# Prefix of a recurrent branch on 8 Trainium2 cores: from "all channels of half 0, then all of half 1" to "four channel groups of both halves, then the other four"

## The edit

Steps 0 to 15 are put in another order: groups 0 to 3 on the first tile of the prefix, groups 0 to 3 on its second tile, then groups 4 to 7 on the first and on the second. `chan(g)` gives a step's channel group, `second(g)` says whether it reads the second tile, and `last_step(g)` gives the step whose carried state it takes over. `lru_block(g)` is the weight block: steps 0 to 15 now name four blocks, where they named eight (each of the four twice), and a block stays in its slot from its first to its last use (block 0 over steps 0 to 5, block 1 over 2 to 7, block 2 over 8 to 13, block 3 over 10 to 15). The second tile of the prefix is read from step 4 instead of 8, and its four loads are issued together ahead of block K0; the first load of the memory tokens stands behind them instead of ahead of the third recurrent block. The sub-steps K, the gates, all arithmetic and the tables of sub-steps stay as they are.

```diff
--- before.py
+++ after.py
@@ -48,6 +48,29 @@
 
 G0 = (0, 24)
 NSTEP = (24, 8)
+
+
+
+
+def chan(g):
+    return g % 4 + 4 * (g // 8) if g < 16 else g % 8
+
+
+def second(g):
+    return g < 16 and g // 4 % 2 == 1
+
+
+def last_step(g):
+
+    if g < 16:
+        return g - 4 if second(g) else None
+    if g < 24:
+        return chan(g) + 4 + 4 * (chan(g) // 4)
+    return g - 8
+
+
+def lru_block(g):
+    return chan(g) // 2 if g < 16 else g // 2
 
 
 def mixer_ops(p):
@@ -307,8 +330,9 @@
         ORDER = []
         for _p in range(NPASS):
             for f in mixer_ops(_p):
-                if f[0] == "P" and f[1] % 2 == 0:
-                    ORDER.append(("lru", f[1] // 2))
+                if f[0] == "P":
+                    if ("lru", lru_block(f[1])) not in ORDER:
+                        ORDER.append(("lru", lru_block(f[1])))
                 elif f[0] == "K":
                     ORDER.append(("kv", f[1]))
                 elif f[0] in ("H", "U") and f[1] % 2 == 0:
@@ -322,9 +346,9 @@
 
         LAST_USE = {name: 1000 + n for n, name in enumerate(ORDER)}
         for _p in range(NPASS):
-            _first = LAST_USE["lru", G0[_p] // 2] if _p == 0 else LAST_USE["gate", 1, 0]
+            _first = LAST_USE["lru", 0] if _p == 0 else LAST_USE["gate", 1, 0]
             for _n, f in enumerate(mixer_ops(_p)):
-                _k = {"P": ("lru", f[1] // 2), "K": ("kv", f[1]), "H": ("gate", _p, f[1] // 2),
+                _k = {"P": ("lru", lru_block(f[1])) if f[0] == "P" else None, "K": ("kv", f[1]), "H": ("gate", _p, f[1] // 2),
                       "U": ("pool", _p, f[1] // 2)}.get(f[0])
                 if _k is not None:
                     LAST_USE[_k] = _first + _n / 1000.0
@@ -366,7 +390,7 @@
 
             k = name[0]
             if k == "lru":
-                return m_lru.at(2 * name[1] + 1)
+                return m_lru.at({0: 5, 1: 7, 2: 13, 3: 15}.get(name[1], 2 * name[1] + 1))
             if k == "kv":
                 return m_kv.at("end", name[1])
             if k == "gate":
@@ -384,7 +408,7 @@
             return m_ff2.at(name[1], name[2], name[3], 7)
 
 
-        X1P_AT = {("kv", 1): (0, 1), ("lru", 3): (2,), ("kv", 2): (3,)}
+        X1P_AT = {("kv", 0): (0, 1, 2, 3)}
         XM_AT = {("kv", 5): 0, ("kv", 7): 1, ("kv", 9): 2, ("kv", 11): 3}
 
         X1_AT = {("ff2", 0, 3, 2, 1): 0, ("ff2", 0, 3, 3, 0): 1, ("ff2", 0, 3, 3, 1): 2,
@@ -393,7 +417,7 @@
         BANKS = {}
 
         def xsrc(g):
-            return Hv if g < 8 else Xv if g < 16 else Dv if g < 24 else Xv
+            return (Xv if second(g) else Hv) if g < 16 else Dv if g < 24 else Xv
 
 
 
@@ -451,7 +475,7 @@
                 return ins
 
             def proj_in(g, b):
-                name = ("lru", g // 2)
+                name = ("lru", lru_block(g))
                 s = slot(SLOT[name])
                 if g % 2 == 0:
                     ring_wait(name)
@@ -465,7 +489,7 @@
                 def pre(k):
                     if g == 0 and k % 4 == 0:
                         e.wait_ge(*d_x0[k // 4].at("x"))
-                    if g == 8 and k % 4 == 0:
+                    if g == 4 and k % 4 == 0:
                         e.wait_ge(*d_x1[k // 4].at("x"))
                 wide(b, lambda k: s[:, k * 256 + o:k * 256 + o + 128], lambda k: src[:, k, :], KC, pre).then_inc(
                     *m_lru.up(g))
@@ -478,7 +502,7 @@
                 for b, wt, w in ((banks[0], wa, "a"), (banks[1], wx, "x")):
                     take2(b)
                     BANKS["ga", w, g] = b
-                    wide(b, lambda k: wt[:, g % 8, :], lambda k: Bq[g % 2][:, :], 1).then_inc(*m_ga.up(w, g))
+                    wide(b, lambda k: wt[:, chan(g), :], lambda k: Bq[g % 2][:, :], 1).then_inc(*m_ga.up(w, g))
                     hold(b, 2, a_tanh, w, g)
 
             def kv(i, banks):
@@ -743,7 +767,7 @@
             act(dp[:, P_L:P_L + 8], dp[:, P_E:P_E + 8], AF.Ln, bias=1.0).then_inc(*a_par.up("l"))
 
             def tanhs(g):
-                j, ti = g % 8, g % 2
+                j, ti = chan(g), g % 2
                 if g == 0:
                     e.wait_ge(*v_par.at("dp"))
                 if g >= 2:
@@ -957,10 +981,10 @@
             e.wait_ge(*v_keep.at("u0"))
 
             def conv(g):
-                j, ui, xi = g % 8, g % 2, g % 2
+                j, ui, xi = chan(g), g % 2, g % 2
                 cw = C_CONVW + 4 * j
-                if g >= 8:
-                    e.wait_ge(*v_keep.at(g - 8))
+                if last_step(g) is not None:
+                    e.wait_ge(*v_keep.at(last_step(g)))
                 if g == 24:
                     for t in (0, 1, 5):
                         e.wait_ge(*d_ot[t].at(0))
@@ -983,12 +1007,12 @@
                 e.tensor_copy(out=Bq[g % 2][:, :], in_=xc).then_inc(*v_conv.up("cast", g))
 
             def scan(g):
-                j, ti, xi = g % 8, g % 2, g % 2
+                j, ti, xi = chan(g), g % 2, g % 2
                 ta, xc = sv(OTA, ti, 0, T), sv(OXC, xi, 0, T)
                 e.wait_ge(*a_tanh.at("x", g))
                 stt(xc, sv(OTI, ti, 0, T), 1.0, xc, ALU.add, ALU.mult).then_inc(*v_b.up("ix", g))
                 e.wait_ge(*a_sqrt.at(g))
-                if g < 8:
+                if last_step(g) is None:
                     e.memset(sv(OTA, ti, 0, 1), 1.0).then_inc(*v_rst.up(g))
                     e.wait_ge(*v_rst.at(g))
                 elif 16 <= g < 24:
@@ -998,8 +1022,8 @@
                 e.wait_ge(*v_b.at("ix", g))
                 stt(xc, xc, 0.5, ta, ALU.mult, ALU.mult).then_inc(*v_b.up("b", g))
                 e.wait_ge(*v_b.at("b", g))
-                if g >= 8:
-                    e.wait_ge(*v_car.at(g - 8))
+                if last_step(g) is not None:
+                    e.wait_ge(*v_car.at(last_step(g)))
                 if g == 16:
                     e.wait_ge(*v_car.at("flag"))
                 e.tensor_tensor_scan(out=ta, data0=sv(OA, ti, 0, T), data1=xc, initial=car_h[:, j:j + 1],
@@ -1186,10 +1210,10 @@
             load(wx[:], w_x.rearrange("h i j -> i h j"), d_wg, "x")
             for name in ORDER[1:]:
 
-                if name == ("lru", 2):
-                    load(AB[:, 20544:24640], memk, d_mem, 0)
                 for q in X1P_AT.get(name, ()):
                     load(X[:, q * 4096:(q + 1) * 4096], xpk[1][:, q * 4096:(q + 1) * 4096], d_x1[q], "x")
+                if name == ("kv", 0):
+                    load(AB[:, 20544:24640], memk, d_mem, 0)
                 if name in XM_AT:
                     q = XM_AT[name]
                     load(RG[:, 16384 + q * 4096:20480 + q * 4096], xk[0][:, q * 4096:(q + 1) * 4096], d_xm,
```

## The computation

```python
def hybrid_mixer(x, ...):                       # x (4, 4096, 2048)
    proj = x @ w_in                             # -> pool | lru | gate, 1024 each
    y_pool = multiscale_pool(u_pool, w_pool, b_pool, pool_scale)
    h = rg_lru(causal_depthwise_conv(u_lru, conv_w, conv_b), w_a, b_a, w_x, b_x, lam)
    y_lru = h * jax.nn.gelu(u_gate)
    return jnp.concatenate([y_pool, y_lru], axis=-1) @ w_out

def rg_lru(x, w_a, b_a, w_x, b_x, lam):         # per head of 128 channels
    r = sigmoid(xh @ w_a + b_a); i = sigmoid(xh @ w_x + b_x)
    log_a = -LRU_C * r * softplus(-lam)
    a = exp(log_a); mult = sqrt(-expm1(2 * log_a)); mult = 1 at token 0
    h_t = a_t * h_(t-1) + mult_t * (i * x)_t    # scan over the tokens
```

## Where the time went without the edit

| | |
|---|---|
| median of 3 runs | 3025.48 us |
| lowest, highest | 3012.55, 3345.36 us |
| profiled execution | 3041.91 us, slowest core's span 3040.4 us |
| spans of all cores in it | 2986.3 to 3040.4 us, granted clock 0.978 to 0.985 |
| TensorE busy over the span | 2855.7 us (94%) |
| VectorE, ScalarE busy | 1072.9 us (35%), 806.5 us (27%) |
| chain that ended last, by engine | PE 77%, DMA 13%, DVE 5%, issue 3% |
| its share of `RG<-wall` (weight blocks) and `H<-xpk` (prefix tile) | 5% and 1% |
| loads of weight blocks | 208 of 1024 KB, median 10.0 us from issue to landing |

### Profiler output for the unedited kernel

One profiled execution on the slowest core, in us unless ns is written; L12 is line 12 of the kernel. 1 busy time (PEld: TensorE's weight loads), 2 busy tenths in 40 slices (PEclk: granted clock), 3 DMA queues, 4 the chain that ended last, 5 costly groups with the idle time before them and its releaser, 6 DMA issues.

```text
span 3040.4 us, 34142 instructions; the slowest of 8 cores (2986.3 to 3040.4 us)
## 1 busy us (share of the span) xinstructions
PE 2855.7 (94%) x13504; PEld 1319.5 (43%) x13504; DVE 1072.9 (35%) x1335; ACT 806.5 (27%) x1026; POOL 176.1 (6%) x266
## 2 busy tenths in 40 slices
PE   5788998699899999999999999998999999999997
PEld 2444444244344444444444444443444444444443
DVE  3755357184901101101005588658201001011025
ACT  3566455012230020120120165121410210210213
POOL 1000000000000000000000000000000000000005
PEclk9999999899999999999999999999999999999998
DMA  9999887947563444434446645577543533434432
GB/s 158 167 168 143 135 146 131 233 103 156 97 125 68 85 83 70 83 70 70 83 82 140 167 72 136 145 146 132 103 84 71 96 71 68 85 70 83 82 57 111
DMA packets 133708, 332.66 MB, mean 109 GB/s; under 512 B 91568, under 2 KB 92848, under 8 KB 97968
## 3 DMA queue, kind: packets, MB, share of 16 engines
q0 software_dynamic: 38112, 254.89, 47.3%
q1 hardware_dynamic: 95440, 75.59, 9.8%
HBM read 522.40 MB, written 25.17 MB: 180 GB/s over the span
## 4 chain that ended last, share of the span: by engine, by line
PE 77%; DMA 13%; DVE 5%; issue 3%; ACT 1%; SPq 0%; POOLq 0%; DVEq 0%; POOL 0%; ACTq 0%
PE pd L602 33%; PE pd L680 29%; PE pd L449 12%; DMA RG<-wall 5%; DVE A L939 4%; DMA X<-B 2%; DMA A<-xtok 2%; DMA H<-xpk 1%; DMA H<-H 1%; PE pd L497 1%; DMA v_s<-X 1%; PE pd L621 1%; PE pd L516 1%; PE pd L511 1%; DVE st L1080 1%
## 5 line engine op out<-in xcount | busy, mean ns | idle before, releaser
L602 PE MATMUL pd<-RG,H 128*128 128x512 bf16 x5440 | 1185.6, 381 | 36.0 <-DVE A L939 36.0
L680 PE MATMUL pd<-X,RG 128*128 128x512 bf16 x4096 | 889.7, 380 | 19.0 <-DMA X<-B 19.0
L602 PEld LDWEIGHTS pd<-RG,H 128*128 128x128 bf16 x5440 | 533.5, 98 | 686.2 <-issue 51.7
L680 PEld LDWEIGHTS pd<-X,RG 128*128 128x128 bf16 x4096 | 401.7, 98 | 506.1 <-issue 25.9
L942 DVE TENSOR_TENSOR A<-A,pd 128x512 f32<-128x512 f32 x192 | 131.6, 686 | 1094.0 <-PE pd L602 1093.8
L738 ACT ACTIVATE pd<-pd 128x1024 f32<-128x1024 f32 (+1 forms) x152 | 132.9, 874 | 1254.9 <-PE pd L680 1254.9
L939 DVE SCALAR_TENSOR_TENSOR A<-A,pd 128x512 f32<-128x512 f32 x192 | 130.4, 679 | 451.8 <-PE pd L602 374.1
L1179 POOL DMA_DIRECT2D RG<-wall x208 | 110.5, 533 | 2532.3 <-PE pd L602 1009.6
L449 PE MATMUL pd<-X,RG 128*128 128x512 bf16 x1024 | 225.8, 381 | 4.4 <-DMA RG<-wall 3.9
L449 PE MATMUL pd<-RG 128*128 128x512 bf16 x768 | 171.3, 383 | 9.3 <-DMA RG<-wall 8.1
L738 ACT ACTIVATE H<-pd 128x1024 bf16<-128x1024 f32 (+1 forms) x168 | 151.6, 902 | 35.1 <-PE pd L449 21.0
(11 more groups left out here) (82 smaller groups left out, 1187.7 us busy)
## 6 DMA issues: line engine op xcount, KB each, us to landing
RG<-wall POOLq DMA_DIRECT2D x208, 1024.0 KB, 10.0
A<-xtok SPq DMA_DIRECT2D x16, 1024.0 KB, 6.9
RG<-lnp SPq DMA_DIRECT2D x12, 1024.0 KB, 8.6
RG<-m_s POOLq DMA_DIRECT2D x8, 1024.0 KB, 6.9
RG<-v_s POOLq DMA_DIRECT2D x8, 1024.0 KB, 12.7
out_tok<-A SPq DMA_DIRECT2D x8, 1024.0 KB, 5.1
out_tok<-A SPq DMA_DIRECT2D x16, 512.0 KB, 2.6
H<-xpk POOLq DMA_DIRECT2D x4, 1024.0 KB, 25.7
```

Source lines behind the costliest of these rows:

```text
L602: ins = e.matmul(bank(b), lhsT=lhs(n), rhs=rhs, start=(n == 0), stop=(n == nk_each * len(blocks) - 1))
L680: ins = e.matmul(bank(b), lhsT=s[:, k * 256 + o:k * 256 + o + 128], rhs=Xv[:, k, half * 512:(half + 1) * 512], start=(k == 0), stop=(k == ...
```

## Timing with the edit

Faster: a run takes 0.68% less time than it did.

| | before | changed |
|---|---|---|
| median | 3025.7 us | 3006.9 us |
| ratio, 95% interval | | 0.9932, 0.9916 to 0.9949 |
| profiled execution, span | 3041.91, 3040.4 us | 2999.85, 2998.3 us |
| step 16 starts, mean of the 8 cores | 256.3 us | 232.8 us |
| first matmul of the output projection, mean of the cores | 532.2 us | 506.2 us |

The ratio is 20.6 us of 3025.7 us, with an interval of 15 to 25 us; it leaves out the slow executions, in which the cores of a die show a lower granted clock, while the medians take all 18 of each kernel. The changed kernel is faster by a little. On the same cores step 16 starts 23.5 us earlier, and the output projection 26.0 us earlier: all of the gain has been made before step 16, and it is kept.

A forecast was written before the change was run, and what follows sets the result against it. Transfers were taken to bound the first 300 us. Four fewer loads give 27.5 us, less 5 us taken off, net about 23 us from 3019 us (2996); predicted 2997 us, 8 times in 10 between 2982 and 3016 us.

The forecast's parts named there:

- The saving lies on the path: Behind step 16: TensorE's work is full and simply starts earlier, so all 27.5 us of the four loads count.
- The price of a load: Before step 16: 258.20 us over some 37.5 loads of 1024 KB, 6.9 us each; four fewer give 27.5 us.
- The 5 us taken off: Steps 8 to 15: two slots left for K blocks leave queue gaps, TensorE and VectorE near limits; 5 us less gain.
- The second prefix tile: Step 4: tile needed at about 80 us, landing at about 75 us, so at most a few us given back.
- The way to the other side: K blocks with two slots: 10 us per K instead of 8, 25 to 35 us more over twelve, ending about 3030 us.
- the starting point: Whole kernel before the change: 3019 us, mean of the two lower timings 3012.55 and 3025.48 us.

## Looking back

### Why the prediction was nearly right, and which two terms were not

The prediction gave 2997 us, with 2982 to 3016 us as its range, from 23 us less; the median is 3006.9 us, and the ratio 0.9932 is 20.6 us less (15 to 25). The mechanism came out as forecast, but part of the closeness is luck: at the start of step 16, the first step on the core's own tokens, the terms were 27.5 us for four loads less 5 us, and what was measured fits 25.5 us less 2 us, so an error of 2 us and one of 3 us nearly cancel.

**The cause of the gain.** Four weight loads of 1024 KB fewer, in the first 250 us where the transfers were the limit. Before the change the DMA share (how full the DMA queues were) was 1.00 over the first 230 us, as the mean of the cores. With four such loads put back, which nobody reads, and everything else as in the changed kernel, the ratio went back to 0.9987 (0.9962 to 1.0011) and step 16 of the mixer started at 263.1 us, where the changed kernel has 232.8 to 235.4. With the new order of steps but eight loads and no block kept, the ratio was 0.9998 (0.9973 to 1.0023). So the order of the steps by itself gave nothing (with the reservation that every core then waited 4.6 to 6.9 us for the second prefix tile in step 4); what it does is to make four of the loads unnecessary. With the new order, no block kept and the four repeated loads cut to a sixteenth, the gain came back almost whole: ratio 0.9938 (0.9906 to 0.9970).

**The saving lies on the path and is kept.** The prediction said that TensorE is full behind step 16 and that all of its work would simply start earlier. Right: step 16 starts 23.5 us earlier as the mean of the cores (23.3 in a second pair of traces), the output projection 26.0 us (21.6), and the time falls by 20.6 us (21.5 there, from the ratio 0.9929).

**The price of a load was too high.** The prediction divided 258.20 us by 37.5 loads, 6.9 us each. But by then 42.5 MB had moved on that core, the bytes of 40.5 such loads, with 3.2 MB of stores and small transfers of the second queue among them. By the rate of the stretch, a load is 1.05 MB at 164.6 GB/s, which is 6.4 us, and four are 25.5 us instead of 27.5. The run with four unread loads put back does not decide between the two prices: step 16 came 27.7 us later than in the changed kernel's trace of another chip, with later loads held up three times on the way.

**The 5 us taken off were too much.** The prediction gave two reasons for them together: two kept blocks leave only two slots for the blocks that fold the attention's weights (K blocks), which leaves gaps in the queue, and TensorE and VectorE come nearer to their own limits. The gap is there, but earlier than in the steps 8 to 15 that it named: the queue share at 75 to 100 us, as the mean of the cores, is 0.87 where it was 1.02, because no load is issued on the slowest core between 10.4 and 89.6 us, when step 5 releases the first kept block. It costs nothing that could be measured: with a fifth slot for the K blocks up to K9 the queue was full there (1.01), the ratio was 0.9929, the same as the changed kernel's 0.9929 on the same chip, and step 16 started at 236.3 against 235.4 us; with no block kept and the four repeated loads cut to a sixteenth it was 238.3 us. Whether a further slot would help in steps 12 to 15, no run tests. The second reason holds for TensorE: at 200 to 225 us the queue share is 0.87 too, and TensorE is busy 25.00 of 25 us at a granted clock of 1.00, so with a tenth of the transfers gone TensorE itself is now the limit in part of the stretch. The extra slot only moved the idle queue time there (0.79 as the mean of the cores, against 0.88 without it). The two stretches make 6.5 us of unused queue time, where before it was 1.5 us (0.94 at 100 to 125 us). That is 5 us more, and only 2 us are missing between 25.5 and 23.5 us; no run shows how the one becomes the other.

**The second prefix tile came a little late.** The prediction had it land at about 75 us for a need at about 80, where it had taken the gate matmul behind step 4 (80.45 us) for step 4 itself; in the kernel before, that step starts at 70.79 us. In the changed kernel it started at 71.06 us on the slowest core, with no wait for the tile, but three of the eight cores waited 0.64 to 0.85 us for its last quarter, and in a second pair of traces five of them 0.92 to 2.75 us, as here:

```profile
77.23 2.67 PE L473 MATMUL pd<-X,RG 128*128 128x512 bf16 x8 [2.75 <-DMA X<-xpk]
```

That is "at most a few us", as said, from a margin that was not there.

**The way to the other side did not open.** It said that with two slots each of the K blocks would still take 20 us from issue to landing, 10 us per K block instead of 8, and that the time would end at about 3030 us. (Twelve times 2 us are 24 us, not the 25 to 35 us that it gave.) Half of its premise came true: the K blocks that TensorE waited for still took 20.95, 21.90 and 17.05 us from issue to landing. But they were only three of those behind step 8, with waits of 6.98, 3.66 and 6.58 us on the slowest core. Most of a landing time is queueing, as the transfer itself is 6.4 us by the rate of the stretch, and the queue is shorter when fewer loads stand in it: in the first 230 us the median over all blocks fell from 26.1 to 16.4 us.

**The level.** 6.7 of the 10 us by which the predicted time lies below the median come from the starting point, 3019 us as the mean of two timings, where the median of the kernel before over 18 runs is 3025.7 us.

**The place of a load that is left out counts.** In the old order, the four repeated loads cut to a sixteenth moved step 16 only to 244.2 us, and in the new order to 238.3 us (before: 256.3 and 258.7 us in two traces). In the old order the first load that is saved stands behind the one that TensorE waits for next, and until that wait is over no slot becomes free, so the queue share fell to 0.76 at 100 to 125 us. The two runs are from different chips, and how much of the 6 us between them is that was not isolated.

**What the rate itself is.** The loads convert f32 to bf16, and the profile counts what lands: 174 GB/s at 50 to 75 us in the kernel before, with a full queue that carried only such loads, so 348 GB/s are read:

```profile
50.00:75.00 25.00, 20.88 (x90) 8.99 (x89) 21.51 (x25) 22.59 (x21) 1.57 (x3) 0.93 1.02 174
```

The Trainium skill, "DMA: Bandwidth & Descriptors", Specifications, gives about 358 GB/s as a core's share of the memory; the measured 348 agrees with a limit on the side that is read. By that page 2 MiB read per load would be 5.9 us (an estimate). No run here halved the bytes read while the bytes landed stayed the same, so which side binds is not shown.

### What to carry to other kernels

Where the DMA share is 1.0 and the compute engines wait, the bytes moved are the cost: price a load by the rate of that stretch (bytes over GB/s), not by elapsed time over a count of the loads alone, which puts all other traffic on their account. An order that lets a block be used twice before it is given up is worth the transfer time of the loads that it saves (here 23.5 us of 25.5), and only until another engine becomes the limit; look at each engine's busy time in each stretch to see how far that is. Before a price is put on a smaller buffer pool, compare the time from issue to landing with the queue that stands ahead: its median shrank with the traffic here, from 26.1 to 16.4 us.

### What had not been expected of the hardware

After a wait of 7 us for a block, the same 32 matmuls of 128x256 took 5.23 us instead of 3.66 us, and the granted clock of that stretch (125 to 150 us) was 0.86: part of the work ran at the lower of the two clock levels (1.2 and 2.4 GHz). The stretch, and the three such waits on the changed kernel's slowest core:

```profile
125.00:150.00 25.00, 18.02 (x109) 11.21 (x107) 14.82 (x16) 11.63 (x12) 1.59 (x3) 0.86 1.02 165
```

```profile
138.74 5.23 PE L521 MATMUL pd<-A,RG 128*128 128x256 bf16 x32 [6.98 <-DMA RG<-wall]
...
166.66 4.93 PE L535 MATMUL pd<-A,RG 128*128 128x256 bf16 x32 [3.66 <-DMA RG<-wall]
...
189.43 5.48 PE L521 MATMUL pd<-A,RG 128*128 128x256 bf16 x32 [6.58 <-DMA RG<-wall]
```

They cost 1.57, 1.27 and 1.82 us beside the waits themselves. Over the first 230 us the granted clock rose from 0.912 to 0.935 as the mean of the cores; what that is worth in time was not isolated.

The even cores, which hold the first half of a sequence and so compute the prefix on zeros, gained more at step 16 than the odd ones: 26.5 against 20.6 us in the first pair of traces and 24.3 against 22.3 in the second. With a fifth slot for K blocks added both kinds reached step 16 together, at 236.4 and 236.2 us. No run tells why.
